# FFN up-projection with one 512-column matmul for both token parts, four banks a group

### Which function is being tuned?

```python
D_MODEL = 2048; SEQ = 256; D_FF_2 = 5632; FFN_CONV = 3

def dwconv(x, w, b, left):
    k, length = w.shape[0], x.shape[1]
    xp = jnp.pad(x, ((0, 0), (left, k - 1 - left), (0, 0)))
    y = b
    for j in range(k):
        y = y + xp[:, j:j + length] * w[j]
    return y

def conv_ffn(h, w_up, conv_w, conv_b, w_down):
    z = dwconv(h @ w_up, conv_w, conv_b, FFN_CONV // 2)
    g, v = jnp.split(z, 2, axis=-1)
    return (jax.nn.silu(g) * v) @ w_down
...
    h_lat = h_lat + m_l[:, :, 5] * conv_ffn(n_l, ffn_w_up[i], ffn_conv_w[i], ffn_conv_b[i], ffn_w_down[i])
    return rmsnorm_2(h_lat, final_g)
```

### What was edited?

In the up-projection the stationary `whi` tile now meets all 512 columns of `xs` (high and low parts of the tokens) in one matmul, and `wlo` the 256 high columns in a second one, added onto the first half of the same bank. So a group takes four banks, one for each output tile: even groups `bank`, odd groups `mis`. The two halves of a bank are added afterwards: ACT copies the second half into a new tile `zs`, DVE adds the first half to it. The convolution then reads `zs`, and its steps, the sigmoid, the products and their splits are called between the units of the next group (`after`) and no longer all ahead of them. The first FFN group waits for all banks of the groups before. Down-projection groups use banks 0 and 1 of `bank` or of `mis`.

```diff
--- before.py
+++ after.py
@@ -119,6 +119,7 @@
         gend = place("gend", o_v + 8 * KB, [P, D])
         zt = place("zt", o_v + 16 * KB, [P, MT, T])
         gt = place("gt", o_v + 20 * KB, [P, MT, T])
+        zs = place("zs", o_v + 24 * KB, [P, 2, MT, T])
 
         aring = place("aring", o_ada, [P, 2, UW])
         aacc = place("aacc", o_ada + 8 * KB, [P, D])
@@ -203,6 +204,8 @@
         gelu_ready = sem("gelu_ready")
         prod_ready = sem("prod_ready")
         zt_ready = sem("zt_ready")
+        conv_done = sem("conv_done")
+        zl_ready = sem("zl_ready")
         sg_ready = sem("sg_ready")
         gate_ready = sem("gate_ready")
         ada_used = sem("ada_used")
@@ -270,6 +273,12 @@
         def tiles(ap):
             return ap.rearrange("p (a t) -> p a t", a=2)
 
+        def sum_bank(j, b):
+
+            if j < G_FF:
+                return bank[2 * (j % 2) + b]
+            return (bank, mis)[j % 2][b]
+
         def evac_at(j):
 
             return G_OUT * GU + 12 if j == G_OUT else first_unit(j) + units_of(j)
@@ -363,13 +372,27 @@
                         mm = pe.matmul(o, wlo[:, slot, c], h, start=False, stop=sp_, skip_group_check=True)
                 mm.then_inc(unit_used, 1)
 
-            def token_unit(src, kt0, n, first, last, pb):
+            def wide_unit(kt0, n, first, last, banks):
+
+                pe.wait_ge(lo_ready, n + 1)
+                slot = n % RING
+                for k in range(UK):
+                    for m in range(MT):
+                        c = slice(k * NC + m * P, k * NC + (m + 1) * P)
+                        st, sp_ = first and k == 0, last and k == UK - 1
+                        pe.matmul(banks[m][:, :], whi[:, slot, c], xs[:, kt0 + k, :], start=st, stop=False,
+                                  skip_group_check=True)
+                        mm = pe.matmul(banks[m][:, 0:T], wlo[:, slot, c], xs[:, kt0 + k, 0:T], start=False, stop=sp_,
+                                       skip_group_check=True)
+                mm.then_inc(unit_used, 1)
+
+            def token_unit(src, kt0, n, first, last, banks):
                 pe.wait_ge(lo_ready, n + 1)
                 slot = n % RING
                 for k in range(UK):
                     c = slice(k * NC, (k + 1) * NC)
                     for b in range(2):
-                        o = bank[pb + b][:, :]
+                        o = banks[b][:, :]
                         h = src[:, kt0 + k, b * P:(b + 1) * P]
                         l = src[:, kt0 + k, T + b * P:T + (b + 1) * P]
                         pe.matmul(o, h, whi[:, slot, c], start=first and k == 0, stop=False)
@@ -380,12 +403,14 @@
             def group(j, src, token=True, wait=None, between=None):
                 n, units = first_unit(j), units_of(j)
                 if j >= 2:
-                    pe.wait_ge(bank_free, 2 * j - 2)
+                    pe.wait_ge(bank_free, 2 * j if j == G_FF else 2 * j - 2)
                 for u in range(units):
                     if wait:
                         pe.wait_ge(*wait(u))
                     if token:
-                        token_unit(src, UK * u, n + u, u == 0, u == units - 1, 2 * (j % 2))
+                        token_unit(src, UK * u, n + u, u == 0, u == units - 1, [sum_bank(j, b) for b in range(2)])
+                    elif j >= G_FF:
+                        wide_unit(UK * u, n + u, u == 0, u == units - 1, (bank, mis)[j % 2])
                     else:
                         feature_unit(UK * u, n + u, u == 0, u == units - 1, 2 * (j % 2))
                     if between:
@@ -530,7 +555,7 @@
                 if u == 0:
                     pe.wait_ge(bank_free, 2 * (G_OUT + g) - 2)
                 pe.wait_ge(mix_lo, u + 1)
-                token_unit(hs, UK * u, G_OUT * GU + i, u == 0, u == GU - 1, 2 * g)
+                token_unit(hs, UK * u, G_OUT * GU + i, u == 0, u == GU - 1, bank[2 * g:2 * g + 2])
                 if i == 4:
                     heads_to_features(1)
             for g in (2, 3):
@@ -943,29 +968,38 @@
             split(first_unit(G_FF) + RING - 1)
             features(3, G_FF)
 
-            def conv(j, pair, off):
+            def low_parts(j):
                 act.wait_ge(unit_used, evac_at(j))
+                for m in range(MT):
+                    act.activation(zs[:, j % 2, m, :], (bank, mis)[j % 2][m][:, T:], ACT.Copy).then_inc(zl_ready, 1)
+
+            def centre(j, pair, off):
                 if off == 0:
                     act.wait_ge(hid_lo, 2 * (H_F + pair))
                 for b in range(2):
+                    act.wait_ge(bank_free, 2 * j + b + 1)
                     if off:
                         act.wait_ge(gate_ready, pair * 2 + (b + 1))
                     for m in range(2):
                         tile = pair * 4 + (off + 2 * b + m)
-                        ins = act.activation(zt[:, 2 * b + m, :], bank[2 * (j % 2) + b][:, m * T:(m + 1) * T],
+                        ins = act.activation(zt[:, 2 * b + m, :], zs[:, j % 2, 2 * b + m, :],
                                              ACT.Identity, bias=cw[:, tile:tile + 1, 3], scale=cw[:, tile:tile + 1, 1])
                     ins.then_inc(zt_ready, 1)
 
-            def gate(j, pair):
-                conv(j, pair, 0)
-                for b in range(2):
-                    act.wait_ge(bank_free, 2 * j + b + 1)
+            def gate(i, j, pair):
+                if i == 0:
+                    centre(j, pair, 0)
+                if i in (1, 2):
+                    b = i - 1
+                    act.wait_ge(conv_done, pair * 4 + b + 1)
                     act.activation(gt[:, 2 * b:2 * b + 2, :], zt[:, 2 * b:2 * b + 2, :], ACT.Sigmoid
                                    ).then_inc(sg_ready, 1)
 
-            def value(j, pair, tile):
-                conv(j, pair, FF2T)
-                for b in range(2):
+            def value(i, j, pair, tile):
+                if i == 0:
+                    centre(j, pair, FF2T)
+                if i in (2, 3):
+                    b = i - 2
                     act.wait_ge(prod_ready, pair * 2 + b + 1)
                     act.activation(hs[:, tile + 2 * b:tile + 2 * b + 2, 0:T], tiles(t1[:, b, :]), ACT.Copy
                                    ).then_inc(hid_hi, 1)
@@ -974,12 +1008,15 @@
                 ups = 8 if c < 2 else 6
                 for p in range(ups // 2):
                     j, pair = G_FF + 12 * c + 2 * p, 4 * c + p
-                    body(j, None, done=RING if j == G_FF else 0)
-                    gate(j, pair)
-                    body(j + 1, None)
-                    value(j + 1, pair, 4 * p)
+                    body(j, None, after=lambda i: value(i, j - 1, pair - 1, 4 * (p - 1)) if p else None,
+                         done=RING if j == G_FF else 0)
+                    low_parts(j)
+                    body(j + 1, None, after=lambda i: gate(i, j, pair))
+                    low_parts(j + 1)
                 for g in range(4):
                     def after(i, g=g):
+                        if g == 0:
+                            value(i, j + 1, pair, 4 * p)
                         if c == 2 and g == 3 and i == 2:
                             sqrt_table()
                     body(G_FF + 12 * c + ups + g, (lambda g=g: gated_squares(S_END, g, 8)) if c == 2 else None,
@@ -1432,7 +1469,7 @@
             def gated(j, g, gate, squared):
                 dve.wait_ge(unit_used, evac_at(j))
                 for b in range(2):
-                    dve.tensor_tensor(t0[:, b, :], bank[2 * (j % 2) + b][:, :], gate[:, g * NC:(g + 1) * NC], ALU.mult
+                    dve.tensor_tensor(t0[:, b, :], sum_bank(j, b)[:, :], gate[:, g * NC:(g + 1) * NC], ALU.mult
                                       ).then_inc(bank_free, 1)
                 for b in range(2):
                     o = x[:, b, g * NC:(g + 1) * NC]
@@ -1470,58 +1507,76 @@
             features(3, lambda i: normalised(3, S_ATT, i), G_FF,
                      first=lambda i: split(first_unit(G_FF) + RING - 1) if i == 0 else None)
 
-            def conv(j, pair, off):
-                for b in range(2):
-                    dve.wait_ge(zt_ready, pair * 4 + (b + 1 + (2 if off else 0)))
-                    for tap in (0, 2):
-                        for m in range(2):
-                            tile = pair * 4 + (off + 2 * b + m)
-                            o = zt[:, 2 * b + m, 1:T] if tap == 0 else zt[:, 2 * b + m, 0:T - 1]
-                            s = m * T + (0 if tap == 0 else 1)
-                            ins = dve.scalar_tensor_tensor(out=o, in0=bank[2 * (j % 2) + b][:, s:s + T - 1],
-                                                           scalar=cw[:, tile:tile + 1, tap], in1=o,
-                                                           op0=ALU.mult, op1=ALU.add)
-                        if tap == 0:
-                            link(ins)
-                    ins.then_inc(bank_free, 1)
-
-            def gate(j, pair):
```

(72 more changed lines are left out.)

### What did one profiled run look like?

The page is one execution under the profiler, slowest core; times in us unless marked ns, Lnnn a source line. Parts: engine busy times, 40 slices in busy tenths (PEclk is TensorE's granted clock), DMA queues, the critical chain, the costliest instruction groups (busy, mean ns, idle before and its releaser), DMA issues.

```text
span 2464.0 us, 33317 instructions
## 1 busy us (share of the span) xinstructions
PE 2401.7 (97%) x13408; PEld 2104.7 (85%) x13408; DVE 1633.9 (66%) x1872; ACT 1162.9 (47%) x1420; POOL 58.8 (2%) x42
## 2 busy tenths in 40 slices
PE   7999999999999999997999999999999999999997
PEld 7989787888888888886888888888999899989996
DVE  5884656777677677687666777555666566665665
ACT  6553445544544534546544443445545344444443
POOL 0330000000000000000000000000000000000000
PEclk9999999999999999999999999999999999999999
DMA  6435465888888888875987886564555655555554
GB/s 233 137 126 163 165 190 187 304 286 276 285 282 282 272 282 289 277 272 192 343 289 262 277 299 217 185 205 146 183 191 184 195 171 197 183 193 180 190 179 145
DMA packets 152200, 549.18 MB, mean 223 GB/s; under 512 B 17776, under 2 KB 19056, under 8 KB 151280
## 3 DMA queue, kind: packets, MB, share of 16 engines
q1 hardware_dynamic: 152048, 547.05, 65.6%
HBM read 544.89 MB, written 2.10 MB: 222 GB/s over the span
## 4 chain that ended last, share of the span: by engine, by line
PE 93%; DVE 3%; ACT 2%; issue 1%; DMA 0%; SPq 0%; POOL 0%; DVEq 0%; ACTq 0%
PE bank L375 21%; PE bank L376 21%; PE bank L377 21%; PE bank L361 9%; PE bank L362 9%; PE bank L363 9%; PE mis L459 1%; PE mis L429 1%; PE mis L406 1%; PE mis L584 1%; DVE wlo L1032 1%; ACT whi L649 0%; DMA raw<-wstream 0%; ACT wide L640 0%; PE mis L436 0%
## 5 line engine op out<-in xcount | busy, mean ns | idle before, releaser
L1032 DVE TENSOR_TENSOR wlo<-raw,whi 128x1024 fp32r<-128x1024 f32 x824 | 1002.0, 1224 | 722.7 <-ACT whi L649 719.9
L649 ACT ACTIVATE whi<-raw 128x1024 fp32r<-128x1024 f32 x824 | 864.8, 1058 | 1038.7 <-PE bank L377 700.6
L361 PE MATMUL bank<-xs,whi 128*128 128x256 f32 x1792 | 510.2, 285 | 1.5 <-issue 0.8
L362 PE MATMUL bank<-xs,whi 128*128 128x256 f32 x1792 | 508.1, 284 | 0.0
L363 PE MATMUL bank<-xs,wlo 128*128 128x256 f32 x1792 | 508.0, 283 | 0.0
L375 PE MATMUL bank<-whi,hs 128*128 128x512 f32 x1248 | 486.9, 390 | 0.0
L376 PE MATMUL bank<-whi,hs 128*128 128x512 f32 x1248 | 485.6, 389 | 0.0
L377 PE MATMUL bank<-wlo,hs 128*128 128x512 f32 x1248 | 485.6, 389 | 0.0
L375 PE MATMUL bank<-whi,xs 128*128 128x512 f32 x1152 | 455.7, 396 | 4.3 <-DVE wlo L1032 2.8
L377 PE MATMUL bank<-wlo,xs 128*128 128x512 f32 x1152 | 449.6, 390 | 0.0
L376 PE MATMUL bank<-whi,xs 128*128 128x512 f32 x1152 | 449.4, 390 | 0.0
(11 more groups left out here) (161 smaller groups left out, 988.9 us busy)
## 6 DMA issues: line engine op xcount, KB each, us to landing
raw<-wstream SPq DMA_DIRECT2D x824, 512.0 KB, 4.4
aring<-astream SPq DMA_DIRECT2D x192, 512.0 KB, 4.9
x<-xt SPq DMA_DIRECT2D x4, 512.0 KB, 6.6
gate<-rows SPq DMA_DIRECT2D x2, 1024.0 KB, 7.5
gvb<-gvrow SPq DMA_DIRECT2D x8, 256.0 KB, 5.2
out<-acc SPq DMA_DIRECT2D x2, 768.0 KB, 4.4
pw<-poolw SPq DMA_DIRECT2D x1, 1024.0 KB, 9.3
gmix<-rows SPq DMA_DIRECT2D x1, 1024.0 KB, 7.7
```

Source lines behind the costliest of these rows:

```text
L361: pe.matmul(o, whi[:, slot, c], h, start=st, stop=False, skip_group_check=True)
L362: pe.matmul(o, whi[:, slot, c], l, start=False, stop=False, skip_group_check=True)
L649: act.activation(whi[:, slot, :], raw[:, slot, :], ACT.Copy).then_inc(hi_ready, 1)
L1032: dve.tensor_tensor(wlo[:, slot, :], raw[:, slot, :], whi[:, slot, :].bitcast(F32), ALU.subtract).then_inc(lo_ready, 1)
```

### How long did it take before?

| | |
|---|---|
| median of 3 runs | 2468.22 us (2468.14 to 2468.44) |
| profiled execution | 2465.83 us, span 2464.0 us |
| PE busy | 2401.7 us (97%) |
| DVE busy | 1633.9 us (66%) |
| ACT busy | 1162.9 us (47%) |
| chain that ended last | PE 93%, DVE 3%, ACT 2%, issue 1% |
| mean TensorE clock | 0.991 |

### What was expected?

The prediction took TensorE to bound the FFN: 2468.2 us before, less 17.6 for the wide matmuls, plus 1.5 lost in the last down-projection, gave 2452 us, expected between 2447 and 2459.

### Faster or slower?

Run time stayed within half a per cent, down by 0.27%.

The changed kernel took 2461.12 us (median of 8 runs, 2458.85 to 2463.14); the kernel before took 2468.33 us beside it. The ratio is 0.9973, with a 95% interval of 0.9964 to 0.9981: 7.2 us faster, where 16 us were forecast. The profiled execution took 2461.96 us.

A forecast was written before the change was run, and what follows sets the result against it.

The forecast's parts named there:

- TensorE sets the time of the FFN, so a shorter stream shows in the end: FFN stage: TensorE is the limit, busy in all 179.00 us of the second up-projection stretch; DVE and ACT run in its shadow.
- One long and one short matmul in place of three short ones save 12.5 ns, 17.6 us in all: Up-projection: 0.360 us for three matmuls becomes 0.3475 us for two; 1408 triples x 0.0125 us give 17.6 us less.
- ACT and DVE stay off the path in the up-projection: Up-projection groups: added copies and additions cost some 4 us per 22 us group; DVE at most about 4 us late, TensorE unaffected.
- the rival: Inside the units ACT and DVE wait for each other, splits come late: 44 us lost, about 2495 us; chance of slower 0.03.
- The last down-projection loses 1.5 us: Its fifth unit needs the last pair's hidden tiles at about 10.9 us, the low half comes at about 12.4: 1.5 us lost once.

### Why was the prediction half right?

The main cause of the measured outcome: the wide matmul saves 9.1 us of TensorE's time in the up-projection, about half of the 17.6 us forecast, and the work spread over the next units costs 2.4 to 4 us in the last down-projection. With the three short matmuls put back and all else of the change kept, the kernel took 2470.26 us, 9.1 us more than the changed one (2461.12), and its ratio to the kernel before was 1.0009 (0.9999 to 1.0019). That ratio alone does not tell the second part from nothing; the trace does, with 67.45 us for the last down-projection where the kernel before took 65.08.

- **TensorE sets the time of the FFN, so a shorter stream shows in the end.** Right. The three up-projections are 3.15, 3.42 and 2.56 us shorter in the trace, and the first two down-projections are unchanged (87.07 and 87.10 us, both 87.07 before).

- **One long and one short matmul in place of three short ones save 12.5 ns, 17.6 us in all.** This term failed, and it accounts for most of the 9 us between the forecast and the measured time. It took the step of 512 columns from the down-projection and that of 256 from the old up-projection (120 ns), each from a stream of one length, and added them for a stream in which both alternate. It read the long step as 227.5 ns from four rounded starts; over 330 starts it is 226.7 ns, so the sum, 346.7 ns, would even have saved 13.3 ns a pair. The profile after shows 353.3 ns, so 6.7 ns are saved and as much is lost: 1408 x 6.67 = 9.4 us each way. That it takes two lengths, and not a bank, an operand or the traffic of the other engines, is shown: with both matmuls 512 wide all steps are 226.7 ns (232.11 us for 1024), whether each bank is written twice in a row or another one each time; with three short ones in the new four banks all are 120.0 ns; and a down-projection with its third matmul cut to 256 columns lost 13.2 ns a triple.

- **The price is not fixed.** The up-projection with unchanged code ran at 346.67 ns a pair behind that cut down-projection (177.49 us in place of 180.89), and with the two matmuls of a pair exchanged it ran at 346.67 in the first chunk and at 353.33 in the other two, at a granted clock of 1.00 in all. So mixing two lengths does not always cost, and this stream has at least two steady rhythms, seen in one profiled execution of each kernel. A single cut matmul ahead of the chunk did not switch it (180.91 us). What picks the rhythm, and why the slower one costs 6.7 ns, stays open.

- **ACT and DVE stay off the path in the up-projection.** Right. Each of them has 28 to 29 us more of work, and the added copies and additions took 0.38 and 0.42 us each, 3.2 us a group where some 4 were estimated; TensorE waits nowhere for the split of a unit; the rival, in which the two wait for each other and cost 2 us a group, did not come.

- **The last down-projection loses 1.5 us.** The mechanism was right, the place exact, the size too small. DVE finished the low half 12.9 us after the group began (12.4 forecast; 7.9 in the kernel before), and TensorE had been at the fifth unit since 10.9 us: a wait of 2.1 us. With the slow first step behind it (0.50 us in place of 0.23) the stretch is 2.37 us longer in the trace with the three short matmuls back (67.45 us), whose clock stayed up. In the profiled execution of the changed kernel the clock fell to 1.2 GHz for a few microseconds, 1.4 us after the end of the wait (0.66 granted from 2391 to 2396 us), and the stretch took 3.96 us more; the prediction had no term for that. Putting that work ahead again took the wait for the hidden tiles away and made one of 1.3 us for a split: 66.68 us, against 65.08 before and 69.04 after. The Trainium skill (TensorE: Matmul & The Clock Gate, "What's actually happening") says that a gate sets TensorE's clock by how busy it has been recently. The trace agrees as far as the fall comes shortly after the wait; four other kernels with the same wait kept 1.00.

The sum by the traces is -9.13 + 2.37 to 3.96 = -6.8 to -5.2 us; -7.2 us (interval -8.9 to -4.7) were measured.

### What carries over to other kernels?

A step read in a stream of one matmul length holds for such a stream only; where a change mixes two lengths, take the sum of their single steps for the best case: no stretch at full clock was faster here, and in the changed kernel another 6.7 ns a pair took half of the saving. When work is moved behind the splits of the next units, look for the group that reads its result soonest: here it was the shortest one, with six units in place of eight, and it alone paid. Undoing the wide matmul alone told the gain (9.1 us of measured time) and the give-back (2.4 us by the trace, too small for the measured times) apart, where the total showed neither.

### What did the hardware show beyond the forecast?

- In streams of one length the step is the columns at 2.4 GHz plus 13.3 ns, for 256 columns (120.0 ns) as for 512 (226.7 ns). The Trainium skill (TensorE: Matmul & The Clock Gate, "Wait — 56ns, not 53.3ns?") puts the fixed cost of a matmul at about 2.5 ns once the clock is up. The measurement decides: in this kernel, whose matmuls are fp32r with a weight load each, it is 13.3 ns. It shows at the higher clock alone: in the changed kernel's stretch at 1.2 GHz the steps of 512 columns took 426.6 ns, which is the columns at that clock (512 / 1.2 = 426.7) and nothing more.
- Streams of long and short matmuls in turn settled at 346.67 or 353.33 ns a pair. With four long ones and then four short ones it was 350.8 ns, and 352.5 ns with each short one put behind the long one of the next tile. Each value held through a whole chunk, to within about 0.02 ns where steps were averaged over 96 matmuls. Between the two pitches the short step stays at 116.7 ns and the long one takes 230.0 or 236.7 ns. The 6.67 ns between the two pitches are half of the 13.3 ns above.
- The wait of TensorE of 2.0 to 2.1 us in the last down-projection was followed within 1.5 us by a stretch at half clock in four of the eight kernels that have it, and not in the other four. It is worth 1.6 us here (69.04 against 67.44 us in the last down-projection).
